# Gated outputs and token masks turned by DMA transposes in place of TensorE transposes

**Trace summary.** The page is one execution under the profiler, slowest core; times in us unless marked ns, Lnnn a source line. Parts: engine busy times, 40 slices in busy tenths (PEclk is TensorE's granted clock), DMA queues, the critical chain, the costliest instruction groups (busy, mean ns, idle before and its releaser), DMA issues.

```text
span 1904.5 us, 45784 instructions; the slowest of 8 cores (1893.1 to 1904.5 us)
## 1 busy us (share of the span) xinstructions
PE 1798.1 (94%) x14248; PEld 1137.1 (60%) x14248; DVE 1284.2 (67%) x2738; ACT 1206.6 (63%) x2457; POOL 328.6 (17%) x316
## 2 busy tenths in 40 slices
PE   5557999999999999999999999999999999999999
PEld 2113445666666656575757576686786777754444
DVE  4586622578778887888887887667675556764443
ACT  3335438888988888988898766666666666720000
POOL 1571410101011110101010441101101002410000
PEclk8878999999999999999999999999999999999999
DMA  9999341313131232213130424325322115775554
GB/s 297 326 319 301 100 123 45 85 52 87 54 83 61 54 93 64 84 41 89 38 105 24 123 65 146 112 77 158 90 90 89 47 46 154 196 225 152 154 155 138
DMA packets 122797, 225.78 MB, mean 119 GB/s; under 512 B 11458, under 2 KB 69058, under 8 KB 116930
## 3 DMA queue, kind: packets, MB, share of 16 engines
q1 hardware_dynamic: 109124, 201.88, 36.7%
q10 hardware_dynamic: 13440, 20.98, 3.0%
HBM read 197.53 MB, written 25.30 MB: 117 GB/s over the span
## 4 chain that ended last, share of the span: by engine, by line
PE 81%; DMA 6%; DVE 6%; issue 3%; SPq 2%; ACT 1%; POOL 0%; DVEq 0%; ACTq 0%; POOLq 0%
PE ps L1530 23%; PE ps L1534 21%; PE ps L1511 12%; PE ps L1574 6%; PE ps L1550 6%; PE ps L1588 6%; PE ps L1429 2%; DMA RP<-w_ada_t 2%; DVE BMX L1136 2%; PE ps L1601 2%; DMA stg<-w_in_s 2%; PE ps L1540 1%; DMA M<-w_ada_g 1%; DMA RP<-xt 1%; PE ps L1479 1%
## 5 line engine op out<-in xcount | busy, mean ns | idle before, releaser
L1530 PE MATMUL ps<-W,hT 128*128 128x256 bf16 x4096 | 524.2, 272 | 0.1
L1534 PE MATMUL ps<-hT,W 128*128 128x512 bf16 x2048 | 521.3, 380 | 3.0 <-DVE RP L1272 2.6
L1020 ACT ACTIVATE P<-ps,small 128x512 bf16<-128x512 f32 (+3 forms) x640 | 388.3, 621 | 121.9 <-PE ps L1550 119.4
L1530 PEld LDWEIGHTS ps<-W,hT 128*128 128x128 bf16 x4096 | 383.9, 98 | 56.6 <-issue 7.2
L775 POOL CAST W<-stg 128x1024 bf16<-128x1024 f32 x128 | 137.4, 1095 | 1019.8 <-PE ps L1530 498.1
L1321 DVE TENSOR_TENSOR P<-P,mask 128x512 bf16<-128x512 bf16 (+1 forms) x320 | 207.1, 662 | 152.4 <-ACT P L1020 151.2
L1354 DVE TENSOR_SCALAR_CACHE_REDUCE M<-RI,small 128x384 uint8<-128x384 f32 (+7 forms) x196 | 282.7, 1474 | 0.6
L1534 PEld LDWEIGHTS ps<-hT,W 128*128 128x128 bf16 x2048 | 185.3, 98 | 163.0 <-issue 13.3
L1574 PE MATMUL ps<-RP,P 128*128 128x129 bf16 x2176 | 226.8, 220 | 11.4 <-DVE yt L1334 3.6
L1066 ACT ACTIVATE RI<-ps 128x512 bf16<-128x512 f32 (+3 forms) x404 | 204.6, 539 | 28.1 <-PE ps L1588 25.4
L1550 PE MATMUL ps<-RP 128*128 128x128 bf16 x2176 | 221.1, 219 | 1.2 <-ACT P L1020 0.3
(11 more groups left out here) (143 smaller groups left out, 2009.4 us busy)
## 6 DMA issues: line engine op xcount, KB each, us to landing
stg<-w_in_s SPq DMA_DIRECT2D x136, 512.0 KB, 5.1
RP<-w_ada_t SPq DMA_DIRECT2D x32, 1024.0 KB, 9.8
M<-w_ada_g SPq DMA_DIRECT2D x64, 256.0 KB, 3.6
BMX<-x SPq DMA_DIRECT2D x42, 256.0 KB, 4.0
out<-sd ACTq DMA_DIRECT2D x42, 256.0 KB, 4.0
RI<-xt SPq DMA_DIRECT2D x8, 1024.0 KB, 13.2
stg<-w_out SPq DMA_DIRECT2D x16, 512.0 KB, 6.2
M<-w_out SPq DMA_DIRECT2D x16, 512.0 KB, 7.1
```

Source lines behind the costliest of these rows:

```text
L1020: e.activation(out=Pt[k % 4][:, 128 * b0:512], in_=PS[n % 3][:, 128 * b0:512], func=AF.Exp, bias=biasc[:, 16 * h + v:16 * h + v + 1], scal ...
L1530: ins = e.matmul(out=bank[:, 256 * (qh // 2):256 * (qh // 2 + 1)].rearrange("p (r n) -> p r n", r=2), lhsT=hT[:, dh, tb * 128:(tb + 1) * 1 ...
L1534: ins = e.matmul(out=bank, lhsT=W[r][:, dh, :], rhs=hT[:, dh, i * 512:(i + 1) * 512], start=(dh == 0), stop=(dh == 15))
```

**Old kernel.**

- median of 3 runs: 1913.45 us (1908.45 to 1915.84)
- span of the profiled execution, slowest core: 1904.5 us
- spans of all cores: 1893.1 to 1904.5 us
- TensorE busy: 1798.1 us (94%)
- VectorE busy: 1284.2 us (67%)
- ScalarE busy: 1206.6 us (63%)
- GpSimd busy: 328.6 us (17%)
- mean granted TensorE clock, cores: 0.975 to 0.982

**Task.**

```python
h = _rms_norm(x, g_norm) * (1.0 + scale[:, None, :]) + shift[:, None, :]
proj = h @ w_in
qa, ka, va, za, q_idx, k_idx, w_idx, qb, kb, vb, zb = jnp.split(proj, COL_SPLITS, axis=-1)
# group A: every query keeps the 256 keys of highest index score (the token mask)
score = jnp.einsum('bqh,bqhs->bqs', w, jax.nn.relu(logits)) * IDX_HEADS ** -0.5
_, sel = lax.top_k(jnp.where(causal[None], score, NEG_INF), 256)
ya = _dsa_attention(qa, ka, va, q_idx, k_idx, w_idx, slopes)
# group B: own block of 256 keys and the 3 best past blocks
yb = _moba_attention(qb, kb, vb, slopes)
ya = ya.reshape(B, L, D_A) * jax.nn.silu(za)
yb = yb.reshape(B, L, D_B) * jax.nn.silu(zb)
y = jnp.concatenate([ya, yb], axis=-1) @ w_out
return x + gate[:, None, :] * y
```

**Change tried.** The turns of units 1 to 14 (index 0 to 13) and of the query blocks of phases 1 to 7 go to DMA transposes issued by SyncE; those of the last two units and of query blocks 7 and 8 stay as they were. The masks land in a new buffer `mstage` and GpSimd casts them to bytes one phase later, a block after every second projection step. SyncE stores a group B quarter to memory at its next YT step. VectorE waits for the DMA transposes where it waited for TensorE. The bisection's byte output gets a buffer of its own (`junk_t`), the first loads of `w_out` are issued after the last DMA transpose, and the DMA scratch is smaller.

```diff
-        if _s[0] in ("S", "L", "N", "GT", "BM", "MT", "GM", "YT"):
+        if _s[0] in ("S", "L", "N", "GT", "BM", "GM") or (_s[0] == "YT" and _p >= 15) or (_s[0] == "MT" and _p == 8):
             RING[(_p,) + _s] = len(RING)
...
+        mstage = sb("mstage", [128, 2176], BF16)
+        junk_t = sb("junk", [128, 1088], BF16)
...
-        junk = M[:, 1536:3712].bitcast(U8)
+        junk = junk_t[:, :].bitcast(U8)
         mtok = M[:, 1536:3712]
...
+        def mask_columns(tb):
+            c0 = 0 if tb < 8 else 128 * (16 - tb)
+            return slice(c0, c0 + 128 * (tb + 1))
...
@@ SyncE @@
+            def store_y(p, j):
+                e.wait_ge(*d_yt[j].at(p - 1))
+                e.dma_start(out=y_d[p - 1, :, j * 512:(j + 1) * 512], in_=yb[j]).then_inc(*d_ys[j].up(p - 1))
...
-                    elif s[0] == "YT" and p <= 8:
-                        e.wait_ge(*a_ring.at(RING[p, "YT", s[1]]))
-                        e.dma_start(out=y_d[p - 1, :, s[1] * 512:(s[1] + 1) * 512], in_=yb[s[1]]).then_inc(*d_ys[s[1]].up(p - 1))
+                    elif s[0] == "YT" and p < 15:
+                        j = s[1]
+                        if (p, j) > (1, 0) and (p, j) <= (9, 0):
+                            store_y(*((p, j - 1) if j else (p - 1, 3)))
+                        dst = yb[j] if p <= 8 else yTa[:, UNITS[p - 1], j * 512:(j + 1) * 512]
+                        if 2 <= p <= 8:
+                            e.wait_ge(*d_ys[j].at(p - 2))
...
+                        e.wait_ge(*v_y.at(p - 1, j, 1))
+                        e.dma_start_transpose(out=dst.rearrange("p (b t) -> p b t", b=4), in_=yt[j % 2]).then_inc(*d_yt[j].up(p - 1))
+                        if (p, j) == (14, 3):
+                            for cc in range(14):
+                                load_wo(cc)
+                    elif s[0] == "MT" and p < 8 and s[2] == 0:
+                        tb = s[1]
+                        e.wait_ge(*v_mask.at(tb))
+                        if p >= 2:
+                            e.wait_ge(*p_mask.at(17 - p, 17 - p))
+                        e.dma_start_transpose(out=mstage[:, mask_columns(tb)].rearrange("p (i t) -> p i t", i=tb + 1),
+                                              in_=mtok[:, mask_columns(tb)]).then_inc(*d_mt[tb // 8].up(tb))
...
@@ GpSimd @@
+            def mask_block(tb, i):
+                if i == 0:
+                    e.wait_ge(*d_mt[tb // 8].at(tb))
+                mo = mtoff(tb - i) + 128 * i
+                c0 = mask_columns(tb).start + 128 * i
+                e.tensor_copy(out=maskv[:, mo:mo + 128], in_=mstage[:, c0:c0 + 128]).then_inc(*p_mask.up(tb, i))
+
             for ph in range(17):
+                if 2 <= ph <= 8:
+                    turned = iter([(tb, i) for tb in (ph - 2, 17 - ph) for i in range(tb + 1)])
                 for p, s in ORDER[ph]:
+                    if 2 <= ph <= 8 and s[0] == "H" and s[1] >= 4 and s[2] % 2:
+                        for block in [b for b in (next(turned, None),) if b]:
+                            mask_block(*block)
...
@@ ScalarE @@
-                    elif s[0] == "YT":
+                    elif s[0] == "YT" and p >= 15:
...
-                    elif s[0] == "MT":
+                    elif s[0] == "MT" and p == 8:
...
@@ VectorE @@
-                        if j >= 2:
-                            e.wait_ge(*t_ring.at(RING[p, "YT", j - 2]))
-                        elif a:
-                            e.wait_ge(*t_ring.at(RING[p - 1, "YT", j + 2]))
+                        if a or j >= 2:
+                            pp, jj = (p, j - 2) if j >= 2 else (p - 1, j + 2)
+                            e.wait_ge(*(t_ring.at(RING[pp, "YT", jj]) if pp >= 15 else d_yt[jj].at(pp - 1)))
...
+                        if p >= 2:
+                            e.wait_ge(*d_mt[0].at(p - 2))
+                            e.wait_ge(*d_mt[1].at(17 - p))
                         e.tensor_scalar(out=mtok[:, c0:c0 + 128 * (tb + 1)], in0=sa, scalar1=r["thr"], scalar2=None,
                                         op0=ALU.is_ge).then_inc(*v_mask.up(tb))
...
```

More of the change, by code:

```diff
@@ L57, in _op @@
         return self
-    then_inc = wait_ge = matmul = transpose = activation = dma_start = memset = max = _op
+    then_inc = wait_ge = matmul = transpose = activation = dma_start = dma_start_transpose = memset = max = _op
     tensor_copy = tensor_tensor = tensor_scalar = scalar_tensor_tensor = tensor_reduce = reciprocal = affine_select = _op
@@ L343, in build_nc @@
 def build_nc():
-    nc = bass.Bass("TRN2", target_bir_lowering=False, dynamic_dma_scratch_size=8192)
+    nc = bass.Bass("TRN2", target_bir_lowering=False, dynamic_dma_scratch_size=1024)
     def dram(n, s, dt=F32, kind="ExternalInput"):
@@ L484, in build_nc @@
         d_ys = [Sem("d_ys%d" % i, 16) for i in range(4)]
+        d_yt = [Sem("d_yt%d" % i, 16) for i in range(4)]
         d_yr = [Sem("d_yr%d" % c, 16) for c in range(4)]
@@ L488, in build_nc @@
         d_mw = Sem("d_mw", 16)
+        d_mt = [Sem("d_mt%d" % i, 16) for i in range(2)]
         d_mr = {j: Sem("d_mr%d" % j, 16) for j in (2, 3)}
@@ L524, in build_nc @@
         p_gate = Sem("p_gate")
+        p_mask = Sem("p_mask")
         p_wo = Sem("p_wo")
-        sems = [d_const, d_c, d_cb, *d_ada, *d_x[0], *d_x[1], *d_w, *d_we, *d_qs[0], *d_qs[1], *d_qi, *d_ys, *d_yr, *d_gada, d_gb, d_mw, d_mr[2], d_mr[3], *d_wo[0], *d_wo[1], *d_xo, *d_out,
+        sems = [d_const, d_c, d_cb, *d_ada, *d_x[0], *d_x[1], *d_w, *d_we, *d_qs[0], *d_qs[1], *d_qi, *d_ys, *d_yt, *d_yr, *d_gada, d_gb, d_mw, *d_mt, d_mr[2], d_mr[3], *d_wo[0], *d_wo[1], *d_xo, *d_out,
                 t_mod, t_x, t_proj, t_ring, t_acc, t_pv, t_out, a_mod, a_x, a_proj, a_sq, a_ring, a_rs, a_score,
-                v_mod, v_ada, v_x, v_norm, v_proj, v_dg, v_top, v_mask, v_gate, v_pm, v_y, v_out, v_gated, p_const, p_x, p_cast, p_top, p_gate, p_wo]
+                v_mod, v_ada, v_x, v_norm, v_proj, v_dg, v_top, v_mask, v_gate, v_pm, v_y, v_out, v_gated, p_const, p_x, p_cast, p_top, p_gate, p_mask, p_wo]
         def slab(n):
@@ L705, in sp @@
                     load_gate(1)
-                if ph == 15:
-                    for cc in range(14):
-                        load_wo(cc)
                 if ph == 16:
@@ L743, in sp @@
                             e.dma_start(out=keep[j].rearrange("p (n t) -> p n t", n=n), in_=src).then_inc(*d_mr[j].up(p - 1))
-                    elif s[0] == "YT" and p <= 8:
-                        e.wait_ge(*a_ring.at(RING[p, "YT", s[1]]))
-                        e.dma_start(out=y_d[p - 1, :, s[1] * 512:(s[1] + 1) * 512], in_=yb[s[1]]).then_inc(*d_ys[s[1]].up(p - 1))
+                    elif s[0] == "YT" and p < 15:
[5 more added lines that the diff above has]
+                            e.wait_ge(*d_ys[j].at(p - 2))
+                        if p == 9 and j == 0:
+                            for tb in (7, 8):
+                                e.wait_ge(*v_mask.at(tb))
+                                e.wait_ge(*t_ring.at(RING[8, "MT", tb, tb // 8]))
+                        e.wait_ge(*v_y.at(p - 1, j, 1))
[5 more added lines that the diff above has]
+                        tb = s[1]
+                        e.wait_ge(*v_mask.at(tb))
+                        if p >= 2:
+                            e.wait_ge(*p_mask.at(17 - p, 17 - p))
+                        e.dma_start_transpose(out=mstage[:, mask_columns(tb)].rearrange("p (i t) -> p i t", i=tb + 1),
+                                              in_=mtok[:, mask_columns(tb)]).then_inc(*d_mt[tb // 8].up(tb))
                     elif s[0] == "GA":
@@ L1079, in act @@
                         e.wait_ge(*t_ring.at(n))
[L1080 to L1090, removed]
+                        e.activation(out=yTa[:, UNITS[a], j * 512:(j + 1) * 512], in_=PS[n % 3][:, 0:256].bitcast(BF16), func=AF.Identity).then_inc(*a_ring.up(n))
                     elif s[0] == "GT":
@@ L1319, in dve @@
                             e.wait_ge(*a_ring.at(RING[8, "MT", 8, 1]))
+                            e.wait_ge(*p_mask.at(9, 9))
                         e.wait_ge(*a_ring.at(RING[p, "S", k]))
@@ L1343, in dve @@
                             e.wait_ge(*p_top.at(tb))
-                        if p >= 2:
-                            for tb in (p - 2, 17 - p):
-                                e.wait_ge(*t_ring.at(RING[p - 1, "MT", tb, tb // 8]))
                     elif s[0] == "B":
@@ L1502, in output @@
                     e.wait_ge(*a_ring.at(RING[16, "YT", nt // 16]))
+                    e.wait_ge(*d_yt[nt // 16].at(13))
                 if nt < 16 and nt % 4 == 0:
@@ L1622, in pe @@
                         e.transpose(out=bank[0:64, 0:64].bitcast(BF16), in_=mbt, identity=ident_bf).then_inc(*t_ring.up(n))
-                    elif s[0] == "MT":
+                    elif s[0] == "MT" and p == 8:
                         tb, g = s[1:]
                         n, bank = ring(p, *s)
-                        c0 = 0 if tb < 8 else 128 * (16 - tb)
```

(1 more changed line is left out.)

**Effect.** The edit cost 1.3% of the run time.

| | before | after |
|---|---|---|
| median | 1913.45 us | 1937.72 us |
| ratio after/before | | 1.013, 95% interval 1.0104 to 1.0155 |
| span of the profiled execution, slowest core | 1904.5 us | 1930.7 us |
| TensorE busy | 1798.1 us (94%) | 1794.3 us (93%) |
| ScalarE busy | 1206.6 us | 1161.4 us |

The kernel became slower by 1.3%, about 25 us. One run of each kernel fell in a slower state of the chip (2130.91 us before, 2090.13 us after) and is left out of the ratio. 343 of TensorE's 392 transposes are gone, and yet its busy time is only 4 us less.

A forecast was written before the change was run, and what follows sets the result against it. The prediction took TensorE, 94% busy, to bound the stretch that the change acts in. It summed 1913 - 35 (removed transposes and idle) + 10 (stalls at unit ends) = 1888 us, range 1870 to 1925 us.

The forecast's parts named there:

- a gain of 35 us: TensorE, 94% busy: removing 224 output and 119 mask transposes, with the idle before them, takes 35 us off the end nearly whole.
- a stall of 10 us: Ends of units 1 to 7: the second quarter's late turn holds VectorE, perhaps TensorE, 1 to 2 us each, 10 us.
- GpSimd's casts: 119 small mask casts added on GpSimd, about 35 us by its 128x128 row (295 ns), on an engine 17% busy.
- The strongest way to end slower: DMA transposes over 15 us block weight loads; TensorE stands 4 us in 14 units, 56 us; slower by over 0.5%: 0.20.

**Why the prediction was wrong.**

The main cause of the measured outcome is the place of the turns in SyncE's list. A turn was issued where the old TensorE step stood, just before VectorE reuses the buffer that it reads, and for the second quarter of most early units that is at the unit's end, behind a weight slab that must wait for the unit's last projection. VectorE stood 26.3 us in five waits in group B's units (21.7 us of it in the three that came behind a slab) and 6.8 us in group A's units; TensorE stood behind it. With each turn issued right behind the gated output (the stores of the turned quarters moved with it, and nothing else changed), the kernel took 1903.8 us (ratio 0.9966) where the changed kernel has 1.013: about 31 us of 1910. With only the gated outputs turned by DMA, at the late place, the loss was whole (1938.67 us), with only the masks it was none (1904.03 us).

The forecast was 25 us faster, the result is 25 us slower. The miss of 50 us has two terms: a gain of 35 us that measured 6.5 us, and a stall of 10 us that measured 31 us.

- **TensorE bounds the stretch, so what is taken from it comes off nearly whole, 35 us.** This step failed, in size. With the transposes gone and their DMA turns issued early, the kernel gained 6.5 us (ratio 0.9966, 0.9949 to 0.9983), not 35. Doing the 343 transposes twice in the kernel before cost a like amount, 8.8 us (ratio 1.0046, 1.0025 to 1.0067). Of the error, 35 - 19.5 = 15.5 us comes from taking the groups' busy time and the idle time ahead of them as a price: the doubled transposes added 57 ns of busy time each, not 96 or 83. The other 13 us is mostly TensorE waiting for VectorE where it had done transposes, and a lower clock behind such waits. From 500 to 1100 us its idle time grew from 13 to 23 us with the turns issued early, and the granted clock was 0.98 to 0.99 instead of 0.99 to 1.00. At one unit boundary its wait for the norm that frees the next bank grew from 0.21 us to 1.95 us; in the 4 us after it the clock was 0.58, and four projections took 1.75 us instead of 1.02 us. How the 13 us divide between the two wasn't measured. "TensorE: Matmul & The Clock Gate" of the Trainium skill, section "Wait — 56ns, not 53.3ns?", puts the distance of 128-column matmuls at 55 to 56 ns at the full clock, and "Perfetto Trace Analysis" of the Trainium skill, section "Identifying the Most-Contended Engine", calls matmul busy time a bad measure of how close TensorE is to its limit. The traces agree with both: 14 transposes took 0.78 us, 56 ns each, and TensorE was 94% busy while only a fifth of the 31.5 us of removed busy time came off.
- **The late turn makes VectorE and TensorE stand, 1 to 2 us on seven units, 10 us in all.** The mechanism is the one that the runs show, and the size failed: about 31 us. The list has the second quarter's turn at the end of four of the seven units, not of all; in one of the four it stands ahead of the slab, and there VectorE did not wait. In the other three VectorE stood 6.9, 7.9 and 6.9 us. The forecast let each transpose take 3 to 6 us, and the median was 5.3 us (the longest 14.1 us). What was missed is what stands ahead of the turn, a slab of 1 MB just issued on the same queue, and what stands behind it: VectorE had its reductions and the norm that frees a PSUM bank to do after the wait, so TensorE stood 5.5 us at once at one boundary.
- **The clock was left out of the sum.** From 500 to 1100 us TensorE was idle 43 us instead of 13 us, and the granted clock was 0.96 to 0.97 instead of 0.99 to 1.00. At one boundary it stood at 0.50 while TensorE idled and still at 0.54 in the 4 us after, when it was busy again. Between the traces with the turns late and early, which hold the same 13905 matmuls, 24.5 us of the 31.3 us are more idle time and 6.8 us are the same matmuls running longer (one execution of each, on its slowest core).
- **GpSimd's casts, about 35 us on an idle engine, are harmless.** Right: 30.6 us, 297 ns each, no time waited before them, and with masks alone the kernel was 0.2% faster.
- **The strongest way to end slower: transposes of over 15 us that block the weight loads, 1934 us.** Near in its number and wrong in its mechanism. The transposes of outputs landed in 4.6 and 5.4 us (medians) and the weights in 5.4 us (5.1 before). TensorE waited 0.5 us for a weight cast. In place of the weights it was the turn that stood in the queue, behind them.

**What to carry to other kernels.**

Price a removed matmul by the distance from start to start in the timeline, then look at what TensorE would wait for right behind it; the groups' busy time, 31.5 us, overstated the gain about five times. An instruction that fills a wait may give nothing when it goes, and here the added idle time also brought stretches at a lower clock. When a step moves from a compute engine to a DMA queue, look at what the issuing engine must wait for before it reaches the step, and what is already in the queue: issue the transfer where its data become ready, not where the old step stood. A buffer that TensorE freed in time needs its reuse checked against the landing time of the transfer at that place.

**What the runs showed of the hardware.**

A DMA transpose of 128 x 512 bf16 within SBUF, issued where its data became ready, landed in 3.4 us (median of 56; 2.4 to 8.0 us), a plain copy of the same bytes in 2.3 us (1.9 to 8.2 us). Issued where the old TensorE step stood, they took 5.3 and 5.0 us (medians). SyncE spent 1.18 us to issue the transpose and 0.47 us for the copy (medians). The Trainium skill, "Advanced Engine Details and Errata", section "X-Bar Transpose (TRN2)", says that such transposes are as fast as regular DMAs; for a transfer of this size the runs here differ, by 1.1 us of landing and 0.7 us of issue, though the end of the kernel showed no difference (ratios 0.9966 and 0.9967).
